# Two TensorE transposes of an mLSTM layer replaced by DMA transposes, and a per-channel scale moved into the output weights

## The diff under test

Four parts. (1) The keys of four blocks are transposed by one 128x512 DMA transpose, SBUF to SBUF, issued by SyncE every fourth iteration; ScalarE scales from the result in SBUF. (2) The mixed values go to DRAM untransposed, and the load of each tile for the output projection becomes a 512 KB DMA transpose from DRAM to SBUF. (3) That load has three buffers instead of two and is issued two tiles ahead. (4) The head norm's scale is multiplied into the four output weight blocks on VectorE, 64 operations of 128x512 bf16 spread over the loop. The function `dmat` issues a DMA transpose on SyncE; it existed before.

```diff
-    mid_a = nc.dram_tensor("mid_a", [NT, 128, KC, 128], BF16).ap()
+    mid_a = nc.dram_tensor("mid_a", [S, D], BF16).ap()
...
         def r_kt(n):
-            kb.op("pe", lambda: P_.transpose(out=PT[:, 0:128], in_=KT[:, b, sl], identity=IDB),
-                  R=[("KT", b), "IDB"], W=["PT"])
-            kb.op("act", lambda: A_.activation(out=KP[n % 2], in_=PT[:, 0:128], func=AF.Copy, scale=WW[:, col:col + 1]),
-                  R=["PT", "WW"], W=[("KP", n % 2)])
+            kr = (n // 4) % 2
+            kb.op("act", lambda: A_.activation(out=KP[n % 2], in_=KR[kr][:, t % 4, :], func=AF.Copy, scale=WW[:, col:col + 1]),
+                  R=[("KR", kr), "WW"], W=[("KP", n % 2)])
+
+        def k_tr(n):
+            h, t, b, sl = blk(n)
+            kr = (n // 4) % 2
+            kb.dmat(f"kr{kr}", KR[kr], KT[:, b, :], R=[("KT", b)], W=[("KR", kr)])
...
         def r_ob(n):
-            kb.op("act", lambda: A_.activation(out=MK[p], in_=HB[p], func=AF.Copy, scale=ss(2)),
-                  R=[("HB", p), sk], W=[("MK", p)])
-
-        def r_oc(n):
-            for half in range(2):
-                kb.op("pe", lambda: P_.transpose(out=PT[:, 512 + half * 128:640 + half * 128],
-                                                 in_=MK[p][:, half * 128:(half + 1) * 128], identity=IDB),
-                      R=[("MK", p), "IDB"], W=["PT"], inc=(half == 1))
-            for half in range(2):
-                hc = 2 * h + half
-                kb.op("act", lambda: A_.activation(out=MT[m][:, half * 128:(half + 1) * 128],
-                                                   in_=PT[:, 512 + half * 128:640 + half * 128], func=AF.Copy,
-                                                   scale=HG[:, hc:hc + 1]), R=["PT", "HG"], W=[("MT", m)])
-            kb.dma("sp", f"mt{m}", mid_a[t][:, 2 * h:2 * h + 2, :], MT[m].rearrange("p (a b) -> p a b", a=2),
-                   R=[("MT", m)], W=[("mid", t, h)])
+            kb.op("act", lambda: A_.activation(out=MK[m], in_=HB[p], func=AF.Copy, scale=ss(2)),
+                  R=[("HB", p), sk], W=[("MK", m)])
+            kb.dma("sp", f"mk{m}", mid_a[t * 128:(t + 1) * 128, h * 256:(h + 1) * 256], MK[m],
+                   R=[("MK", m)], W=[("mid", t, h)])
...
+        ml = lambda t: t % 3 if t % 3 < 2 or t < 8 else 3
         def ld_mid(t):
             if t < NT and t > midl_done[0]:
                 midl_done[0] = t
-                kb.dma("sp", f"midl{t % 2}", MIDL[t % 2], mid_a[t], R=[("mid", t, h) for h in range(NH_A)],
-                       W=[("MIDL", t % 2)])
+                kb.dmat(f"midl{ml(t)}", MIDL[ml(t)], mid_a[t * 128:(t + 1) * 128, :],
+                        R=[("mid", t, h) for h in range(NH_A)], W=[("MIDL", ml(t))])
 
         def need_mid_a(t):
-            ld_mid(t)
-            ld_mid(t + 1)
-            return [("MIDL", t % 2)]
+            for x in range(3):
+                ld_mid(t + x)
+            return [("MIDL", ml(t))]
+
+        def scale_wo(nb, c):
+            kb.op("dve", lambda: V.tensor_scalar(out=WOA[nb][:, c, :], in0=WOA[nb][:, c, :], scalar1=HG[:, c:c + 1],
+                                                 scalar2=None, op0=ALU.mult), R=[("WOA", nb), "HG"], W=[("WOA", nb)])
...
+        k_tr(0)
         for n in range(-2, NN + 1):
...
-            if 0 <= n - 1 < NN:
-                r_oc(n - 1)
...
+            if n >= 0 and n % 4 == 2 and n + 2 < NN:
+                k_tr(n + 2)
+            for nb, n0 in ((0, 46), (1, 62), (3, 106), (2, 114)):
+                if n0 <= n < n0 + (16 if nb != 2 else 13):
+                    scale_wo(nb, n - n0)
+                    if nb == 2 and n - n0 >= 10:
+                        scale_wo(nb, n - n0 + 3)
...
             if n == 120:
                 ld_mid(0)
+                ld_mid(1)
```

More of the change, by code:

```diff
@@ L235, in build @@
         HB = [al(256, F32, ("HB", i)) for i in range(2)]
-        MK = [al(256, BF16, ("MK", i)) for i in range(2)]
-        MT = [al(256, BF16, ("MT", i)) for i in range(3)]
+        MK = [al(256, BF16, ("MK", i)) for i in range(3)]
+        KR = [al(512, BF16, ("KR", i)).rearrange("p (t c) -> p t c", t=4) for i in range(2)]
         C32 = al(VW, F32, "C32")
@@ L683, in r_ob @@
         def r_ob(n):
-            p = n % 2
+            h, t, b, sl = blk(n)
+            p, m = n % 2, n % 3
             ss = lambda i: SS[p][:, i:i + 1]
             sk = ("SS", p)
-            kb.op("act", lambda: A_.activation(out=MK[p], in_=HB[p], func=AF.Copy, scale=ss(2)),
-                  R=[("HB", p), sk], W=[("MK", p)])
-        def r_oc(n):
-            h, t, b, sl = blk(n)
-            p = n % 2
-            m = n % 3
-            for half in range(2):
-                kb.op("pe", lambda: P_.transpose(out=PT[:, 512 + half * 128:640 + half * 128],
-                                                 in_=MK[p][:, half * 128:(half + 1) * 128], identity=IDB),
-                      R=[("MK", p), "IDB"], W=["PT"], inc=(half == 1))
-            for half in range(2):
-                hc = 2 * h + half
-                kb.op("act", lambda: A_.activation(out=MT[m][:, half * 128:(half + 1) * 128],
-                                                   in_=PT[:, 512 + half * 128:640 + half * 128], func=AF.Copy,
-                                                   scale=HG[:, hc:hc + 1]), R=["PT", "HG"], W=[("MT", m)])
-            kb.dma("sp", f"mt{m}", mid_a[t][:, 2 * h:2 * h + 2, :], MT[m].rearrange("p (a b) -> p a b", a=2),
-                   R=[("MT", m)], W=[("mid", t, h)])
+            kb.op("act", lambda: A_.activation(out=MK[m], in_=HB[p], func=AF.Copy, scale=ss(2)),
+                  R=[("HB", p), sk], W=[("MK", m)])
+            kb.dma("sp", f"mk{m}", mid_a[t * 128:(t + 1) * 128, h * 256:(h + 1) * 256], MK[m],
+                   R=[("MK", m)], W=[("mid", t, h)])
         def qk_stream():
@@ L717, in ld_woa @@
             kb.dma("pool", f"woa{nb}", WOA[nb], a_wo[nb], W=[("WOA", nb)])
-        MIDL = [mv((80 + 4 * i) * K, KC * 128, BF16, ("MIDL", i)).rearrange("p (c n) -> p c n", c=KC) for i in range(2)]
+        MIDL = [mv(l * K, KC * 128, BF16, ("MIDL", i)).rearrange("p (c n) -> p c n", c=KC)
+                for i, l in enumerate((80, 84, 60, 196))]
+        ml = lambda t: t % 3 if t % 3 < 2 or t < 8 else 3
         midl_done = [-1]
@@ L723, in ld_mid @@
                 midl_done[0] = t
-                kb.dma("sp", f"midl{t % 2}", MIDL[t % 2], mid_a[t], R=[("mid", t, h) for h in range(NH_A)],
-                       W=[("MIDL", t % 2)])
+                kb.dmat(f"midl{ml(t)}", MIDL[ml(t)], mid_a[t * 128:(t + 1) * 128, :],
+                        R=[("mid", t, h) for h in range(NH_A)], W=[("MIDL", ml(t))])
         def need_mid_a(t):
-            ld_mid(t)
-            ld_mid(t + 1)
-            return [("MIDL", t % 2)]
+            for x in range(3):
[4 more added lines that the diff above has]
+                                                 scalar2=None, op0=ALU.mult), R=[("WOA", nb), "HG"], W=[("WOA", nb)])
         opA = OutProj(x_in, a_ln_g, a_ln_b, lambda nb, c: WOA[nb][:, c, :], lambda nb: [("WOA", nb)],
-                      lambda t, c: MIDL[t % 2][:, c, :], need_mid_a,
+                      lambda t, c: MIDL[ml(t)][:, c, :], need_mid_a,
                       [(176 * K, 180 * K), (160 * K, 164 * K), (184 * K + 512, 188 * K + 512)], 88 * K, [1, 2, 3],
```

## The computation

```python
def _mlstm_layer(x, w_in, gate_b, conv_w, conv_b, head_g, w_out, ln_g, ln_b):
    u = einsum("bsd,de->bse", x, w_in)          # q,k | v | o | z | gates
    q, k = split(silu(causal_conv(qk, conv_w, conv_b)))
    # chunkwise recurrence: h_t = q_t^T C_t / max(|q_t.n_t|, 1)
    h = _mlstm_chunkwise(qh, kh, vh, ig_h, lf_h)           # [B,H,S,256]
    h = (h - mean(h)) * rsqrt(var(h) + eps)                # per head
    h = h * head_g                                         # per channel
    h = sigmoid(o) * h * silu(z)
    y = einsum("bse,ed->bsd", h, w_out)
    return _layernorm(ALPHA * x + y, ln_g, ln_b)
```

## The kernel as it stood

| what | us |
|---|---|
| time, median of 3 runs | 2689.38 |
| lowest and highest run | 2685.87, 3051.51 |
| the profiled execution, its own time | 2708.24 |
| its span on the slowest core (core 6) | 2707.1 |

### Its profile

The page is one execution under the profiler, slowest core; times in us unless marked ns, Lnnn a source line. Parts: engine busy times, 40 slices in busy tenths (PEclk is TensorE's granted clock), DMA queues, the critical chain, the costliest instruction groups (busy, mean ns, idle before and its releaser), DMA issues.

```text
span 2707.1 us, 47149 instructions; the slowest of 8 cores (2669.8 to 2707.1 us)
## 1 busy us (share of the span) xinstructions
PE 2574.4 (95%) x13428; PEld 1294.1 (48%) x13691; DVE 1924.2 (71%) x3318; ACT 1044.2 (39%) x2259; POOL 186.5 (7%) x348
## 2 busy tenths in 40 slices
PE   6999999999999998999999999999999999989897
PEld 2555555555555663444444444444444444434343
DVE  3555555555555446667699999999999999977777
ACT  2444444444444552223434433434343434331111
POOL 1001000000001100000000000000000000001110
PEclk9999999999999999889999999999999999999999
DMA  9704135141303317666666776666768776676553
GB/s 150 136 10 70 29 54 86 32 81 26 56 10 67 64 35 204 189 187 174 119 109 105 112 114 110 113 109 112 114 117 115 113 108 110 107 150 186 163 180 120
DMA packets 435756, 287.42 MB, mean 106 GB/s; under 512 B 374960, under 2 KB 399152, under 8 KB 431664
## 3 DMA queue, kind: packets, MB, share of 16 engines
q1 hardware_dynamic: 409440, 163.75, 30.2%
q0 software_dynamic: 26064, 120.66, 24.8%
HBM read 238.74 MB, written 49.81 MB: 107 GB/s over the span
## 4 chain that ended last, share of the span: by engine, by line
PE 71%; DVE 10%; DMA 7%; issue 6%; ACT 3%; SPq 1%; POOL 0%; DVEq 0%; ACTq 0%; POOLq 0%
PE PS L882 27%; PE PS L328 13%; PE PS L595 10%; PE PS L478 7%; PE PS L612 5%; PE PS L999 4%; DMA M<-M 4%; PE PS L948 3%; DVE M L497 3%; DMA M<-xT 1%; SPq L135 1%; DMA y<-M 1%; DVE M L970 1%; ACT M L489 1%; DVE M L494 1%
## 5 line engine op out<-in xcount | busy, mean ns | idle before, releaser
L882 PE MATMUL PS<-M 128*128 128x512 bf16 x4011 | 973.3, 380 | 4.2
L970 DVE TENSOR_TENSOR_SCAN M<-M 128x513 f32<-128x513 f32 (+3 forms) x640 | 695.3, 1095 | 70.8 <-ACT M L951 59.1
L882 PEld LDWEIGHTS PS<-M 128*128 128x128 bf16 x4096 | 398.6, 98 | 461.5 <-issue 4.3
L951 ACT ACTIVATE M<-PS 128x512 f32<-128x512 f32 (+3 forms) x640 | 340.4, 534 | 470.8 <-PE PS L948 297.0
L328 PE MATMUL PS<-M 128*128 128x512 bf16 x2006 | 477.2, 398 | 29.0 <-DVE M L355 12.9
L595 PE MATMUL PS<-M 128*128 128x512 bf16 x1969 | 472.4, 379 | 4.7 <-ACT M L615 0.6
L978 DVE TENSOR_TENSOR M<-M 128x512 bf16<-128x512 f32 (+3 forms) x640 | 364.6, 590 | 0.2
L328 PEld LDWEIGHTS PS<-M 128*128 128x128 bf16 x2048 | 206.5, 101 | 293.5 <-issue 132.1
L595 PEld LDWEIGHTS PS<-M 128*128 128x128 bf16 x2048 | 195.0, 98 | 197.0 <-issue 0.5
L478 PE MATMUL PS<-M 128*128 128x512 bf16 x989 | 242.4, 388 | 24.3 <-DMA M<-xT 18.9
L605 DVE SCALAR_TENSOR_TENSOR M<-M 128x256 f32<-128x256 f32 x128 | 54.4, 425 | 276.0 <-ACT M L603 276.0
(11 more groups left out here) (116 smaller groups left out, 1809.0 us busy)
## 6 DMA issues: line engine op xcount, KB each, us to landing
M<-b_wp POOLq DMA_DIRECT2D x64, 512.0 KB, 5.8
y<-M SPq DMA_DIRECT2D x42, 512.0 KB, 2.8
M<-a_g POOLq DMA_DIRECT2D x8, 2048.0 KB, 17.1
M<-x SPq DMA_DIRECT2D x32, 512.0 KB, 5.2
M<-y POOLq DMA_DIRECT2D x28, 512.0 KB, 5.0
M<-M SPq DMA_TRANSPOSE x720, 2.8
y<-M POOLq DMA_DIRECT2D x22, 512.0 KB, 3.2
M<-a_qk POOLq DMA_DIRECT2D x16, 512.0 KB, 9.3
```

The source lines that it names most:

```text
L882: kb.op("pe", lambda: P_.matmul(PS[bank][:, :], lhsT=WR[w][:, c, :], rhs=XTv[:, tb, c, :], start=(c == 0), stop=(c == KC - 1)), R=[("WR", ...
L951: kb.op("act", lambda: A_.activation(out=U[us][:, 512 - w:512], in_=PS[zb][:, 0:w], func=AF.Sigmoid, scale=-scale), R=[("ps", zb)], W=[("U ...
L970: kb.op("dve", lambda: V.tensor_tensor_scan(out=rev(P[ps], 512 - w, 513), data0=rev(U[us], 512 - w, 513), data1=d1, initial=init, op0=ALU. ...
```

## Timing with the edit

Slower: a run takes 1.6% more time than it did.

The changed kernel is slower, by some 43 us on 2688.82 us: 1.0161 times the time before (95% interval 1.0118 to 1.0204). Some executions of any kernel here are disturbed by a lower clock on one die; the ratios leave them out, and the medians (2803.0 us for the changed kernel, 2688.82 us for the one before) do not. Undisturbed, the changed kernel took 2712.75, 2725.8 and 2753.15 us.

A forecast was written before the change was run, and what follows sets the result against it. TensorE was taken to bound the loop, which should give 25 to 31 us, with the projection unchanged within 5 us and the cross layer unchanged: 2689 less 28 is 2661 us, range 2638 to 2690.

The forecast's parts named there:

- TensorE bounds the loop, and what leaves its sequence shortens it: Loop: TensorE busy 98% at full clock, ScalarE and VectorE about half; removing TensorE work shortens it, removing ScalarE work alone doesn't.
- 25 to 31 us: Loop: forecast gain, from 20 us of transposes over 128 iterations and most of 11 us of waits at line 695.
- 14 us of issue plus up to 11 us of waits: Loop, value part: 0.11 us per pair of value transposes, and TensorE's 11 us of waits for the head norm chain.
- the added work lies off TensorE: 32 key transposes and 64 weight scalings on engines half idle or less: Loop: added key transposes and weight scalings were placed on engines half idle or less, off TensorE.
- The prediction's way to a slower kernel: Output projection: slow DRAM transpose, 4 us more per tile, 64 us over 16 tiles against 28 saved, 2725 us; slower: chance 0.07.
- no change, give or take 5 us: Output projection: 2 to 4 us more DMA per tile still fits, and the load is issued two tiles ahead.
- The tile of 17 us at a clock of 0.81: Output projection: a tile takes roughly 17 us at the lowered clock, leaving room for two to four more microseconds of DMA.

## Afterwards

### Why the prediction was wrong

The main cause: the keys' DMA transposes are issued one iteration before ScalarE needs them, and where a large weight load has been sent for just before, they land late. ScalarE works in order and stands at the missing keys, so the PSUM bank that holds the gates stays full, and TensorE stops. On core 0 of the changed kernel, whose granted clock in the loop was 1.00 but for the stretches at its stalls, the loop lasted 944.4 us; with the same transposes issued three iterations earlier, and nothing else altered but one more group ahead of the loop, it lasted 873.7 us. Of the 70.7 us between them, 53.0 us are nine waits of TensorE on ScalarE. Eight of the nine, 51.9 us, end when a key transpose has landed behind a large load; the ninth, 1.1 us, has no load in front, and the kernel with early transposes has one of 0.9 us too. After each of the eight TensorE first ran at a granted clock of 0.50, so that the mean over the next 10 us was 0.71 to 0.86. What is lacking to 1.00 in these eight stretches comes to 18.1 us, and with the waits that makes 71 us.

How this becomes the time can be followed in a second execution (2739.7 us), on its slowest core, beside the slowest of the cores of the kernel before whose clock was not lowered in the projection. Its span is 50.5 us longer (2738.3 against 2687.8 us): the loop took 49.8 us more and began 5.9 us later, the projection took 14.8 us less, and the cross layer 9.0 us more, where it differs by 11 to 30 us between the cores of any one execution.

- **"TensorE bounds the loop, and what leaves its sequence shortens it" held, and was sized too low.** Forecast were 25 to 31 us. With the keys back on TensorE and only the values by DMA the loop lost 31.0 us (911.6 to 880.6); with the keys also by DMA and early enough it lost 38.0 us (to 873.6). The key part is worth 7.0 us, 128 times 0.055 us, as read from the starts in the timeline. The value part (128 pairs of transposes and the waits in front of them) was counted as 14 us of issue plus up to 11 us of waits, and the waits were the term too small. The trace of the kernel before lists 48 of them in the loop, 8.9 us in all. Read from starts instead, 48 of the value transposes came late by 0.35 us each: the step from the first of the 16 value matmuls to the transpose is 1.75 us without a wait, and the excess over that sums to 16.7 us on core 0. A listed wait begins at the modelled end of the last 256-column matmul, 273 ns after its start, while these matmuls follow one another every 109 ns. With 14.3 us of issue that gives 31.0 us.
- **The failed step: "the added work lies off TensorE: 32 key transposes and 64 weight scalings on engines half idle or less."** That was argued from busy shares. A busy share says whether there is room for work, not whether a result is there when an engine that works in order reaches its reader. The key transpose has a reader on whom TensorE's own loop depends. ScalarE had waited for it 148 us in all on core 3, up to 17.0 us at a time. Short waits hide: with the weight loads moved away from the transposes, ScalarE of one core still waited 64.2 us in 31 waits of at most 4.3 us, TensorE 1.6 us, and the loop was 873.7 to 876.0 us on all cores. The long ones do not. The weight scalings did no harm: the kernel with keys on TensorE has them and the 880.6 us loop.
- **What was feared did not happen.** The prediction's way to a slower kernel was a slow transpose from DRAM in the output projection, 4 us more per tile. The transposed load landed in 5.5 us, the plain one in 4.2 us, and the projection took 222 us with either. The direction was missed because the one load with a deep lookahead was doubted, and the one with a lead of one iteration was not.
- **The projection was put at no change, give or take 5 us; it gained 10 to 16 us on cores 0 to 5.** The kernel before with nothing but the third buffer and the load two tiles ahead has the same 222 us; the wait for this load, 9.9 us on one core before, is gone there. The tile of 17 us at a clock of 0.81 that the forecast reckoned with was a matter of two cores in the one profiled execution: cores 6 and 7 took 260 to 262 us there, the other six 232 to 239 us.
- **A second cost was not seen: the start.** The first key transpose was issued at 36 to 37 us among the input loads and landed 17 to 26 us later; the loop then began at up to 117 us (106 to 110 us before), leaving aside cores 2 and 3 of its first profiled execution. With two transposes ahead of the loop it began at 104 to 135 us, and with none at 105 to 109 us, and the time was some 25 us less than with two. How a transpose ahead of the loop makes it begin later was not taken apart.
- **What stays open.** Cores 2 and 3 of the changed kernel's first profiled execution had loops of 969.5 and 978.8 us. They were granted a clock of 0.81 at the loop's start, before their first stall, where core 0 had 1.00; on core 3 that lasted from 124.4 to 226.3 us, which costs 19 us by the clock. With 70.3 us of waits and 17 us lost at 0.50 behind them that is 106 us, and its loop is 105.1 us longer than with early transposes. Why the clock was lowered is not known; a stretch like it, 162 us long, stands in the kernel before, in another place and on other cores (6 and 7), and in none of the other executions that were profiled.

The changed kernel's parts were good and one placement spoiled them: with the key transposes early and none among the input loads, it took 2631 to 2633 us, some 2% less than before. Most of that is the value part's and the lookahead's, since with the keys left on TensorE it took 2635 to 2638 us.

### What to carry to other kernels

When work moves from a busy engine to the DMA queues, ask for each moved result who waits for it in order, how long before it is issued, and which large transfer can be on the same engines in that time; count the landing behind that transfer, not the median. Issue such a small transfer as early as its buffer comes free, since here a change of three iterations in the issue, with no more buffers, was worth 70.7 us of the loop on one core. And test the parts of a change one by one: here the key part alone cost core 0 63.8 us of the loop (944.4 us with it, 880.6 us with the keys back on TensorE), more than the value part (31.0 us) and the lookahead (10 to 16 us) gained.

### What the runs showed of the hardware

Here a small transfer was held up by a large one of another engine's queue until that one was through. The transpose of 128 KB issued by SyncE landed in 2.5 us (median on core 3 of the changed kernel), but in 17.5 us behind 3 MB of GpSimd's loads, at 519.5 us; the last of these loads, issued at 497.0 us, took 22.0 us and landed at 519.0 us. From 502 to 519.6 us the large loads moved 256 packets with 2.62 MB, 10 KB a packet, and SyncE's transfers 688 packets with 0.20 MB, 0.3 KB a packet. The Trainium skill (DMA: Bandwidth & Descriptors, Queues, rings and completion order) says that each DMA engine takes turns between the queues it has work for, one packet at a time. The trace agrees with that as far as it goes: in turns of one packet, a transfer in many small packets has to let most of a transfer in few large ones pass. That it is the number of packets that counts was not tested. On core 0 all ten transposes issued while a load of 2 or 3 MB was under way landed 0.4 to 2.3 us after it; two of them, issued 11 us into a load of 13 to 14 us, took 3.4 us.

The long stalls of TensorE here cost more than their length. After 10.8 us of standing, line 595 ran eight matmuls of 512 columns in 3.36 us, 0.42 us each, at a granted clock of 0.50, which is 1.2 GHz; before it they took 0.216 us each at 1.00, 2.4 GHz. The Trainium skill (TensorE: Matmul & The Clock Gate, Wait — 56ns, not 53.3ns?) gives 426.7 and 215.7 ns for the two levels, and the trace agrees.
